# State space rows of the first output projection ahead of attention's norm

## What was changed

The rows of the first output weight are laid out with the state space half first, and the normed activations follow suit. TensorE multiplies units 0 and 1 of the first chunk (`i1=2`) straight after the products with V, then takes the sums of squares for attention's norm, then units 2 and 3 and the other three chunks. For this the products with V and the transposes all use banks 4 to 7. The softmax scaling goes from ScalarE (8 instructions for each half of the heads) to VectorE (2 instructions with a broadcast factor). ScalarE and VectorE prepare units 2 and 3 of `OUT1` between the parts of the norms. The four modulation products inside the head loop and two of the four behind it are gone from there: three go into the input projection's chunks 1, 5 and 7 and three behind the last chunk of `OUT1`, ahead of the variance of the next norm.

```diff
--- before.py
+++ after.py
@@ -40,9 +40,9 @@
...
 WKV_ADA = 170
+OUT1_ADA = 61
 FFN_A, FFN_B = 12, 10
 AHEAD = 4
-HEAD_ADA = (2, 6, 10, 14)
 UNIT = 2048
@@ -196,6 +196,7 @@
...
         with ExitStack() as under:
+            sb(under, "h_hi_ssm", [P, HT, T])
             prob_t_b = sb(under, "prob_t_b", [P, 4, 384])
@@ -203,6 +204,7 @@
...
         with ExitStack() as under:
+            sb(under, "h_lo_ssm", [P, HT, T])
             prob_t_a = sb(under, "prob_t", [P, 4, 384])
@@ -740,11 +742,11 @@
...
-            def chunk(u0, e0, n0, kind, n_all=UNITS, i0=0, added=None):
+            def chunk(u0, e0, n0, kind, n_all=UNITS, i0=0, i1=4, added=None):
                 def body(c, par_):
...
                     pe.wait_ge(dve_evac, c + (e0 + 1))
-                    for i in range(i0, 4):
+                    for i in range(i0, i1):
                         pe.wait_ge(lo_ready, 4 * c + (u0 + i + 1))
@@ -927,21 +929,24 @@
...
                 if b:
-                    pe.wait_ge(var_ready, 3)
+                    pe.wait_ge(S("prob_t"), 1)
                 for i in range(4):
                     for j, src in enumerate((256, 0, 128)):
-                        last = nc.tensor.transpose(ps[:, 4 - 4 * b + i, j * P:j * P + P], logit[b][:, i, src:src + P], ident[:])
+                        last = nc.tensor.transpose(ps[:, 4 + i, j * P:j * P + P], logit[b][:, i, src:src + P], ident[:])
                 last.then_inc(S("probs_turned"), 1)
+            pe.wait_ge(S("prob_t"), 2)
             for b in range(2):
-                pe.wait_ge(S("prob_t"), b + 1)
                 for i in range(4):
-                    h, o = 4 * b + i, 4 - 4 * b + i
-                    mm(ps[:, o, 0:T], v_tok[:, 0, h * P:h * P + P], prob_t[b][:, i, 0:T], start=True, stop=False)
-                    last = mm(ps[:, o, P:T], v_tok[:, 1, h * P:h * P + P], prob_t[b][:, i, T:384], start=False, stop=True)
+                    h = 4 * b + i
+                    o, c = 4 + h // 2, T * (h % 2)
+                    mm(ps[:, o, c:c + T], v_tok[:, 0, h * P:h * P + P], prob_t[b][:, i, 0:T], start=True, stop=False)
+                    last = mm(ps[:, o, c + P:c + T], v_tok[:, 1, h * P:h * P + P], prob_t[b][:, i, T:384], start=False, stop=True)
                 last.then_inc(S("pv"), 1)
+            chunk(U_OUT1, OUT1, N_SSM, "cols", N_F1, i1=2)(0, OUT1 % 2)
             pe.wait_ge(S("att_out"), 2)
-            stat(3)
-            chunk_runs(pe, 0, 4, OUT1, chunk(U_OUT1, OUT1, N_ATT, "cols", N_F1))
+            stat(3, b=4)
+            chunk(U_OUT1, OUT1, N_SSM, "cols", N_F1, i0=2)(0, OUT1 % 2)
+            chunk_runs(pe, 1, 4, OUT1, chunk(U_OUT1, OUT1, N_SSM, "cols", N_F1))
             stat(4)
@@ -1123,12 +1128,12 @@
...
-            def stream(u0, e0, c0, c1, evac, u_next, ahead=True):
-
-
-
-                hi(c0, 2, u0)
-                hi(c0, 3, u0)
+            def stream(u0, e0, c0, c1, evac, u_next, ahead=True, begin=2):
+
+
+
+                for i in range(begin, 4):
+                    hi(c0, i, u0)
@@ -1241,38 +1246,30 @@
...
-            def scaled(b):
-                act.wait_ge(S("att_r"), b + 1)
-                for q, (o, n) in enumerate(((0, T), (T, P))):
-                    for i in range(4):
-                        last = A(logit[b][:, i, o:o + n], logit[b][:, i, o:o + n], ACT.Identity, bias=pcol("zero"),
-                                 scale=att_r[b][:, 4 * q + i:4 * q + i + 1])
-                last.then_inc(S("probs"), 1)
-
             def turned(b):
                 act.wait_ge(S("probs_turned"), b + 1)
-                nc.scalar.copy(prob_t[b][:], ps[:, 4 - 4 * b:8 - 4 * b, 0:384]).then_inc(S("prob_t"), 1)
+                nc.scalar.copy(prob_t[b][:], ps[:, 4:8, 0:384]).then_inc(S("prob_t"), 1)
...
                 act.wait_ge(S("pv"), b + 1)
-                nc.scalar.copy(qk[:, 4 * b:4 * b + 4], ps[:, 4 - 4 * b:8 - 4 * b, 0:T]).then_inc(S("att_out"), 1)
+                nc.scalar.copy(qk[:, 4 * b:4 * b + 4].rearrange("p (c a) t -> p c (a t)", c=2), ps[:, 4 + 2 * b:6 + 2 * b, :]).then_inc(S("att_out"), 1)
...
                 root(1 + g)
-            scaled(0)
-            scaled(1)
             turned(0)
-            norm(N_SSM, HT, zero[:4])
+            hi(0, 2, U_OUT1)
             turned(1)
+            norm(N_SSM, 0, zero[:4])
+            hi(0, 3, U_OUT1)
             attended(0)
-            norm(N_SSM + 4, HT + 4, zero[:4])
+            norm(N_SSM + 4, 4, zero[:4])
             attended(1)
...
             root(3)
-            norm(N_ATT, 0, zero[:8])
+            norm(N_ATT, HT, zero[:8])
@@ -1318,7 +1315,7 @@
...
-            stream(U_OUT1, OUT1, 0, 4, skip_evac(U_OUT1), U_UP1A, False)
+            stream(U_OUT1, OUT1, 0, 4, skip_evac(U_OUT1), U_UP1A, False, 4)
             act.wait_ge(dve_evac, UP1A + 2)
@@ -1654,13 +1651,15 @@
...
-            def norm(n0, s, src, gains, shifts, dst):
+            def norm(n0, s, src, gains, shifts, dst, between=None):
...
                             op1=ALU.mult).then_inc(n_t, 1)
+                    if between is not None:
+                        between()
                     for k in range(k0, k0 + 4):
@@ -1682,7 +1681,7 @@
...
-            def stream(u0, e0, c0, c1, evac, p0, pairs, u_next=None, ahead=True):
+            def stream(u0, e0, c0, c1, evac, p0, pairs, u_next=None, ahead=True, begin=2):
@@ -1690,7 +1689,7 @@
...
                 for i in range(4):
-                    if i >= 2:
+                    if i >= begin:
                         lo(c0, i, u0)
@@ -1813,8 +1812,8 @@
...
             SOFTPLUS = {(5, 3): 0, (6, 0): 1, (6, 3): 2}
-            in1_ada = ((0, 0, 0, 1), (1, 1, 1, 1), (0, 1, 1, 1), (0, 1, 1, 1), (0, 1, 1, 1), (1, 1, 1, 1), (0, 1, 1, 0),
-                       (1, 1, 1, 1))
+            in1_ada = ((0, 0, 0, 1), (2, 1, 1, 1), (0, 1, 1, 1), (0, 1, 1, 1), (0, 1, 1, 1), (2, 1, 1, 1), (0, 1, 1, 0),
+                       (2, 1, 1, 1))
             for c in range(8):
@@ -1861,8 +1860,6 @@
...
                     head_y(h - 2)
-                if h in HEAD_ADA:
-                    next_ada()
             head_y(SSM_HEADS - 2)
@@ -1888,25 +1885,30 @@
...
                 dve.wait_ge(S("exps"), b + 1)
-                V.reciprocal(att_r[b][:], att_s[b][:]).then_inc(S("att_r"), 1)
-
+                steps.link(V.reciprocal(att_r[b][:], att_s[b][:]))
+                for q, (o, n) in enumerate(((0, T), (T, P))):
+                    last = tt(logit[b][:, :, o:o + n], logit[b][:, :, o:o + n],
+                              att_r[b][:, 4 * q:4 * q + 4].unsqueeze(2).to_broadcast([P, 4, n]), ALU.mult)
+                last.then_inc(S("probs"), 1)
+
+            next_ada()
             logits(0)
...
             var(2, 512)
-            next_ada()
             inverse_sums(0)
-            next_ada()
             inverse_sums(1)
...
             inverse(2)
-            norm(N_SSM, 1, [xbc[:, k] for k in range(4)], [pcol("ssm_g", k) for k in range(4)], zero, HT)
-            norm(N_SSM + 4, 2, [xbc[:, 4 + k] for k in range(4)], [pcol("ssm_g", 4 + k) for k in range(4)], zero, HT + 4)
-            next_ada(2)
-            assert pair == 64
-            var(3, WIDTH)
+            norm(N_SSM, 1, [xbc[:, k] for k in range(4)], [pcol("ssm_g", k) for k in range(4)], zero, 0,
+                 lambda: lo(0, 2, U_OUT1))
+            norm(N_SSM + 4, 2, [xbc[:, 4 + k] for k in range(4)], [pcol("ssm_g", 4 + k) for k in range(4)], zero, 4,
+                 lambda: lo(0, 3, U_OUT1))
+            next_ada()
+            assert pair == OUT1_ADA
+            var(3, WIDTH, 4)
             inverse(3)
-            norm(N_ATT, 3, [qk[:, k] for k in range(HT)], [pcol("attn_g", k) for k in range(HT)], zero, 0)
+            norm(N_ATT, 3, [qk[:, k] for k in range(HT)], [pcol("attn_g", k) for k in range(HT)], zero, HT)
@@ -2002,7 +2004,9 @@
...
             mod_bias(GATE_M, KT)
-            stream(U_OUT1, OUT1, 0, 4, add_to_x(U_OUT1, GATE_M), 64, 4, U_UP1A, False)
+            stream(U_OUT1, OUT1, 0, 4, add_to_x(U_OUT1, GATE_M), OUT1_ADA, 4, U_UP1A, False, 4)
+            for p in range(OUT1_ADA + 16, 80):
+                ada(p, p % 2)
             dve.wait_ge(dve_evac, UP1A + 2)
@@ -2254,7 +2258,7 @@
...
     stream = ([w_in[:, :2048].reshape(KT, P, D), _tile_units(w_in[:, 5632:])[:4 - FIRST_IN1], _units(w_in[:, 3072:4096]),
-               _units(w_in[:, 5120:5632]), _units(w_in[:, 4096:5120]), _units(w_in[:, 2048:3072]), _units(i["w_out"][0])]
+               _units(w_in[:, 5120:5632]), _units(w_in[:, 4096:5120]), _units(w_in[:, 2048:3072]), _units(np.concatenate([i["w_out"][0][WIDTH:], i["w_out"][0][:WIDTH]]))]
               + ffn(i["w_up"][0], i["w_down"][0], g_first)
```

## The program it belongs to

```python
def first_block(x, c, w_ada, b_ada, ...):
    mod = jax.nn.silu(c) @ w_ada[l] + b_ada[l]
    shift_m, scale_m, gate_m, shift_f, scale_f, gate_f = jnp.split(mod[:, None, :], 6, axis=-1)
    h = rms_norm(x, norm_mix_g[l]) * (1.0 + scale_m) + shift_m
    proj = h @ w_in[l]
    q, k, v, xs, z, bmat, cmat, dt_raw = jnp.split(proj, split_at, axis=-1)
    attn = moba_attention(q, k, v, rel_bias)      # 256 tokens: one causal block, 8 heads of 128
    attn = rms_norm(attn, attn_norm_g[l])
    ssm = ssd_mixer(xs, z, bmat, cmat, dt_raw, ...)   # 16 heads, ends in two group norms
    mix = jnp.concatenate([attn, ssm], axis=-1) @ w_out[l]
    x = x + gate_m * mix
    h = rms_norm(x, norm_ffn_g[l]) * (1.0 + scale_f) + shift_f
    x = x + gate_f * conv_ffn(h, w_up[l], conv_ffn_w[l], conv_ffn_b[l], w_down[l])
    return rms_norm(x, final_norm_g)

def reference(x, c, ...):
    x = first_block(x, c, ...)
    return second_block(x, c_2, ...)   # another block: RWKV and pooling mixer, gated FFN
```

## Baseline

| | before |
|---|---|
| time, median of 3 runs | 2593.97 us (2586.66 to 2598.97) |
| profiled execution, its own time | 2591.33 us |
| span of its trace | 2589.2 us |
| mean granted TensorE clock | 0.975 |
| busy, TensorE matmul / weight load | 93% / 91% |
| busy, VectorE / ScalarE / GpSimd | 72% / 44% / 4% |
| moved by DMA | 615.73 MB, 238 GB/s |

### One profiled run, no edit

One profiled execution on the slowest core, in us unless ns is written; L12 is line 12 of the kernel. 1 busy time (PEld: TensorE's weight loads), 2 busy tenths in 40 slices (PEclk: granted clock), 3 DMA queues, 4 the chain that ended last, 5 costly groups with the idle time before them and its releaser, 6 DMA issues.

```text
span 2589.2 us, 51201 instructions
## 1 busy us (share of the span) xinstructions
PE 2416.3 (93%) x21520; PEld 2354.5 (91%) x21520; DVE 1864.8 (72%) x2201; ACT 1132.5 (44%) x1255; POOL 95.9 (4%) x184
## 2 busy tenths in 40 slices
PE   4899958899999999999989888999999999999997
PEld 4899848899999999999889888888999999999997
DVE  6988878787777677777788666668877554555645
ACT  3344364355543334443543354533554443344433
POOL 0020000000000000000000000000000000000000
PEclk8999979999999999999999999999999999999999
DMA  8988947767778867778569222218576455555552
GB/s 357 421 332 321 352 163 279 273 249 266 296 276 309 331 253 276 277 276 325 226 232 339 79 101 97 97 65 309 214 284 249 178 181 192 179 180 186 186 213 97
DMA packets 88526, 615.73 MB, mean 238 GB/s; under 512 B 9656, under 2 KB 13264, under 8 KB 14928
## 3 DMA queue, kind: packets, MB, share of 16 engines
q1 hardware_dynamic: 65216, 445.07, 46.1%
q0 software_dynamic: 23184, 168.83, 17.3%
HBM read 609.64 MB, written 4.22 MB: 237 GB/s over the span
## 4 chain that ended last, share of the span: by engine, by line
PE 76%; DVE 13%; ACT 5%; DMA 4%; issue 2%; SPq 0%; DVEq 0%; ACTq 0%; POOLq 0%
PE ps L739 23%; PE ps L740 23%; PE ps L741 23%; DVE first_raw L1635 2%; DVE w_lo L1623 1%; DMA w_raw<-in_w_stream 1%; DMA ada_raw<-in_ada_stream 1%; DVE ada_raw L1635 1%; DMA first_raw<-in_ada_stream 1%; ACT w_hi L1104 1%; DVE w_lo L1619 1%; PE ps L736 1%; PE ps L625 1%; DVE xbc L1770 1%; PE ps L776 1%
## 5 line engine op out<-in xcount | busy, mean ns | idle before, releaser
L739 PE MATMUL ps<-h_hi,w_hi 128*128 128x256 f32 x4480 | 1284.3, 287 | 80.3 <-DVE h_lo L1751 33.1
L740 PE MATMUL ps<-h_lo,w_hi 128*128 128x256 f32 x4480 | 1275.3, 285 | 0.0
L741 PE MATMUL ps<-h_hi,w_lo 128*128 128x256 f32 x4480 | 1275.0, 285 | 0.0
L739 PEld LDWEIGHTS ps<-h_hi,w_hi 128*128 128x128 f32 x4480 | 868.0, 194 | 90.3 <-issue 35.6
L1619 DVE TENSOR_TENSOR w_lo<-w_raw,w_hi 128x2048 fp32r<-128x2048 f32 x299 | 683.5, 2288 | 318.9 <-ACT w_hi L1098 318.7
L1098 ACT CAST w_hi<-w_raw 128x2048 fp32r<-128x2048 f32 x298 | 567.5, 1907 | 690.1 <-DMA w_raw<-in_w_stream 680.0
L740 PEld LDWEIGHTS ps<-h_lo,w_hi 128*128 128x128 f32 x4480 | 867.9, 194 | 0.4
L741 PEld LDWEIGHTS ps<-h_hi,w_lo 128*128 128x128 f32 x4480 | 867.7, 194 | 0.0
L1635 DVE SCALAR_TENSOR_TENSOR ada_raw<-ada_raw,ada_c 128x2048 f32<-128x2048 f32 x160 | 365.3, 2284 | 36.9 <-DMA ada_raw<-in_ada_stream 36.7
L739 PE MATMUL ps<-hid_hi,w_hi 128*128 (+1 forms) x1344 | 375.6, 280 | 6.0 <-DVE w_lo L1619 5.4
L740 PE MATMUL ps<-hid_lo,w_hi 128*128 (+1 forms) x1344 | 375.3, 279 | 0.0
(11 more groups left out here) (349 smaller groups left out, 1570.4 us busy)
## 6 DMA issues: line engine op xcount, KB each, us to landing
w_raw<-in_w_stream SPq DMA_DIRECT2D x372, 1024.0 KB, 5.0
ada_raw<-in_ada_stream POOLq DMA_DIRECT2D x160, 1024.0 KB, 7.3
first_raw<-in_ada_stream SPq DMA_DIRECT2D x32, 1024.0 KB, 10.1
kept_raw<-in_w_stream SPq DMA_DIRECT2D x4, 1024.0 KB, 8.4
x<-in_x_t SPq DMA_DIRECT2D x1, 2048.0 KB, 10.1
cs_b<-cs_rows SPq DMA_DIRECT2D x4, 512.0 KB, 6.2
x_kept<-x SPq DMA_DIRECT2D x1, 2048.0 KB, 14.1
out_t<-x SPq DMA_DIRECT2D x4, 512.0 KB, 2.6
```

The costliest lines, as they stand in the source:

```text
L739: mm(o, hi, r_hi, start=first, stop=False, **kw)
L740: mm(o, hi, r_lo, start=False, stop=False, **kw)
L741: return mm(o, lo, r_hi, start=False, stop=last, **kw)
```

## On the chip

Change in run time: +0.52%.

The changed kernel takes 2607.21 us (median of 10 runs, 2602.74 to 2614.65) against 2593.86 us for the kernel before (median of 10 runs, three of which are those of the table ahead): a ratio of 1.0052, 95% interval 1.0039 to 1.0064, so 13 us slower. The forecast was 2587 us.

The account below looks back on a forecast made before the run. The prediction took a chain of small steps to bound the stage up to the output projection, and nearly full TensorE and DMA inside OUT1; -8.5 + 2 + 1, called some 6 us less, gave 2587 us, between 2574 and 2599.

Parts of the forecast that it names:

- The three doubled products in the input projection: Input projection: three more modulation products there should cost about 1 us.
- The prediction's way to a slower kernel: Products delay input weight stream about 3 us each, late third piece costs 5, OUT1 gains nothing: 2608 us; slower: 0.09.
- The output projection: OUT1: unit 2 starts about 13 us earlier, of which 8 to 9 us are kept at OUT1's end.
- the 6.14 us of idle TensorE: Idle time ahead of OUT1: not filled, only moved behind unit 1, since the sums of squares wait behind units 0 and 1.
- unit 2 would start 13 us earlier: Output projection: unit 2 should start about 13 us earlier.
- four products in a row would hold unit 4: Output projection: VectorE takes four modulation products before unit 4's low part; 8 to 9 us stay at OUT1's end.
- The DMA as the limit of the output projection: OUT1: the DMA at 368 GB/s has no room to catch up, leaving 8 to 9 us at the end.
- The head loop: Head loop: without modulation products ScalarE sets the pace at 1.11 us a head; about 4 to 5 us less over 16 heads.
- Softmax scaling on VectorE: Softmax: scaling overlaps the exponentials and the last scaling of 3.52 us leaves the chain; about 4 us less.
- The products behind the output projection: Behind OUT1: three products nearly fit VectorE's 7.34 us wait, but the third piece loads some 2 us late.

## Review

### Why the prediction was wrong

The forecast was 2587 us, some 6 us faster (its terms, -8.5 + 2 + 1, add up to 5.5 us, which is 2588.5 us); the changed kernel took 2607.21 us, 13 us slower than 2593.86. The cause is one rule broken in two places: more modulation products were put between two low parts of weight units on VectorE than had their pieces loaded, so the low part waited for a load, and TensorE for the low part. By the trace the two places cost 10.8 us in the input projection and 10.3 us in the output projection, against 9.2 us that the heads and the softmax won and 2.7 us that the products behind the output projection lost: 14.6 us at the first feed-forward matmul. With the three products of the first place taken back and made ahead of attention's variance the kernel took 2601.23 us (1.0018 of the kernel before, instead of 1.0052); with two of the four products of the second place made there 2599.49 us (1.0013).

- **The three doubled products in the input projection: forecast about 1 us, measured 10.8 us.** This is one of the two steps that failed. The prediction gave no reason for its 1 us, which is less than the 2.21 us of a single product on VectorE. A product also needs a piece of 1 MB, there are two slots, and the next load starts only when a product has freed one. The prediction counted this wait for the products behind the output projection, and not here. In the input projection such a load took 6.45 and 8.98 us on the chain of waits, so the second product of a pair waited 2.72 and 4.24 us, the next unit's low part came 5.0 us later (168.88 us instead of 163.89 at chunk 1), and TensorE stopped 3.18 and 3.26 us. The kernel before, with nothing but three of its head loop's products moved to these places, took 2604.28 us, 1.0030 of what it was. With a pass of 2.28 us on VectorE in these places and no further load, the last matmul of the input projection came 2.0 us later and not 10.8: the load is the larger part. The prediction's way to a slower kernel did name these products, at 3 us each, but as contention in the weight stream; the weights were there, and what came late was the second piece. That its 2608 us lies next to the measured time is luck: it gave 5 us to the third piece behind the output projection, which cost 2.7, and neither gain nor loss to the output projection, which lost 10.3. The Trainium skill, in "DMA: Bandwidth & Descriptors", section Bandwidth, gives 6.15 us for a load of 1 MB issued from GpSimd; the trace has 4.96 us for the load behind OUT1 and 6.45 us at chunk 1 on either side of that, and 8.98 and 9.29 us, well past it, while weights stream.

- **The output projection: forecast no loss between the first product with V and its end, measured 10.3 us.** This is the other failed step, a term that was mis-sized. That the 6.14 us of idle TensorE would only move behind unit 1 was right (6.13 us). That unit 2 would start 13 us earlier was right but for the loss ahead of it: it starts at 414.74 us instead of 415.99, 1.2 us earlier, or 12.0 with the 10.8 us of the input projection added. That four products in a row would hold unit 4 was seen too, but mis-sized: the forecast let some 4 of the 13 us go there. The third and the fourth product waited 3.52 and 4.15 us for their loads, the chain of waits has a load of 9.29 us in it, and TensorE stopped 9.27 us. With two of the four made in VectorE's idle time ahead of attention's variance the stop was gone and the first feed-forward matmul came at 517.85 us instead of 529.16. Order alone does not help: with the low parts of units 4 and 5 ahead of the four products, TensorE stopped 11.45 us ahead of unit 6, and the kernel took 2615.44 us.

- **The DMA as the limit of the output projection: not borne out.** The forecast had 368 GB/s as the bound that takes the early start away. With two of the four products moved, TensorE ran without a stop from unit 2 on. From unit 4 to the last matmul of OUT1 that kernel and the kernel before both took 69.0 us, TensorE busy throughout, with 368 and 366 GB/s moved. So time lost earlier is not caught up there, as forecast, but TensorE is full as well; that the DMA sets the pace is not shown. In the changed kernel's stretch with the long stop (420 to 440 us) it moved only 315 GB/s.

- **The head loop: forecast 4 to 5 us, measured 4.3 us.** Without products ScalarE's 0.69 + 0.41 us set the pace, as forecast. From the last matmul of the input projection to the gating the kernel before takes 32.6 us, the changed one 28.3.

- **Softmax scaling on VectorE: forecast about 4 us, measured 4.9 us** between the gating and the first product with V. Of these, 3.9 us lie behind the first logit; the other 1.0 us was not forecast: the logits no longer wait for the bias, and one product stands there instead.

- **The products behind the output projection: forecast 2 us late, measured 2.7 us.** The third piece was loaded in 4.96 us into a slot that the first product had freed, and the variance waited for it.

- **The clock.** After the 9.27 us stop the granted clock was 0.69 of full speed between 437.2 and 445 us (0.50, the 1.2 GHz level, up to 441 us), and 1.00 again from 445 us on; matmuls at the lower level start 0.21 us apart instead of 0.12. Unit 4 took 7.9 us for it, where a unit at full clock takes 5.8. This makes a stop dearer than its length and was left out of the forecast for the stop that it did see. The Trainium skill, in "TensorE: Matmul & The Clock Gate", Part 1 on the clock gate, states that the array falls to 1.2 GHz when idle; the trace agrees after the 9.27 us.

What stays open: a kernel with both places mended was not tried; four products in the idle time ahead of attention's variance already hold it up by 2.0 us, and both mends need six there. The terms that were measured (9.2 us won, 2.7 lost) suggest that it would be some 6 us faster than before, if the six found a place at no cost; that is a sum, not a measurement. A third slot for the pieces, which would test the wait for the load directly, was not tried either. With the sums of squares taken ahead of units 0 and 1 the first feed-forward matmul came 8.9 us earlier than in the changed kernel, but the time, 2605.35 us, shows only about half of that, within the intervals.

### What to carry to other kernels

A piece of work that is moved into an engine's idle time brings its load with it: count how many pieces are loaded ahead (here two) and how long the next load takes in that stretch (here 5 to 9 us), not only the engine's busy share. Work fed by a short stream of loads should stand evenly between the steps that another engine waits for, one to a step, and a run longer than the number of slots belongs only where nothing waits behind it; to put it behind the next step instead of before it only moved the stop here. When a stage before gains and a stage behind loses, list the shift of a few fixed points against the kernel before; here that split a loss of 13 us into five terms at once.

### What the hardware showed unexpectedly

Two stops of nearly the same length treated the clock differently. After the stop of 3.18 us at chunk 1 the granted clock fell to 0.72 between 171 and 177 us; after the stop of 3.26 us at chunk 5 it stayed at 1.00 (stretches of the changed kernel: busy of PE, PEld, DVE, ACT, POOL; clock, DMA share, GB/s):

```profile
171.00:177.00 6.00, 5.78 (x36) 5.78 (x37) 5.38 (x6) 2.54 (x2) 0.53 (x1) 0.72 0.95 343
...
269.30:275.00 5.70, 5.69 (x47) 5.69 (x48) 4.49 (x3) 2.98 (x2) 0.53 (x1) 1.00 0.86 332
...
437.20:445.00 7.80, 7.75 (x47) 7.79 (x48) 7.09 (x8) 1.90 (x1) 0.53 (x1) 0.69 0.64 250
445.00:450.00 5.00, 5.00 (x44) 5.00 (x43) 5.00 (x4) 0.00 (x0) 0.53 (x1) 1.00 0.81 247
```

The length of such a stop does not decide it in the other kernels either: with the sums of squares taken first the clock fell after a stop of 2.73 us at chunk 1 (0.61 over the next 3.5 us), and with two products moved earlier it stayed at 1.00 after one of 3.02 us there.

A load of 1 MB of the second stream took between 4.96 us, behind OUT1, and 9.32 us, beside the weight stream, on the chains of waits here.
